# Norms transposed by DMA in a two-layer hybrid decoder on eight cores

## The diff under test

- The second norm of each stage and the first norm of layer 1 are no longer transposed on TensorE. VectorE scales a chunk and multiplies it by the gain (`hb_g`, the gain held in all partitions in `gB`), and a transposing DMA issued by ScalarE writes it to hT (`h_move`). TensorE waits for these DMAs instead. The second norm has eight buffers, the first norm of layer 1 four.
- The folded `w_out` of sequence 0 is stored in DRAM, and sequence 1 loads it instead of folding.
- The tap loads go in pieces of 16 and 15 rows in place of 31.
- At the start x chunks 4 to 15 are issued by GpSimd and not by SyncE, the small parameters come earlier, and the first stage's fold and output weights are loaded once all of the convolution's input (y) is in place. The last quarter of y is moved ahead of the first Toeplitz blocks there.
- The first ring loads wait for the last gating product, and the first load of `wd` for the last transposing DMA of the second norm.

```diff
+    wo_d = nc.dram_tensor("wo_scratch", [L, 128, 8 * D], BF16).ap()
+
     top = nc.sbuf_top
...
     act = alloc("act", [128, 6, S], BF16, rA())
+    gB = alloc("gB", [128, D], F32, rD(8192))
+    c = rD()
+    hb_more = [alloc("hbm%d" % i, [128, D], BF16, c) for i in range(4)]
     c = rD()
...
     d_wo = Count(nc, "dma_wo", values, 16 * 3)
+    d_wf = [Count(nc, "dma_wfold%d" % i, values, 16) for i in range(2)]
     d_p = [Count(nc, "dma_p%d" % i, values, 16 * (16 if i < NJ - 1 else 8)) for i in range(NJ)]
...
     d_ring = [Count(nc, "dma_ring%d" % i, values, 32) for i in range(NRING)]
     def hb_of(tag, tc):
+        if tag[0] == 2:
+            return (hb_main + hb_more)[tc % 8]
         return hb_edge[tc % 2] if edge(tag) else hb_main[tc % 4]
...
+    def by_dma(tag):
+        return tag[0] == 2 or tag[0] == 1 and tag[2] > 0
+
+    def hb_ring(tag):
+        return 8 if tag[0] == 2 else 4
+
     def hb_on_act(tag, tc):
-        return tc % 2 == 1 if tag[0] == 1 else tc % 4 == 3
+        return tc % 2 == 1
...
         for c4 in (2 * i, 2 * i + 1):
-            e.dma_start(out=wlF[32 * c4:32 * c4 + CW, :, :],
-                        in_=conv_w_d[:, :, c4 * NG:(c4 + 1) * NG].rearrange("l k g -> k l g")).then_inc(d_wl[i].sem, 16)
+            for k0, k1 in ((0, 16), (16, CW)):
+                e.dma_start(out=wlF[32 * c4 + k0:32 * c4 + k1, :, :],
+                            in_=conv_w_d[:, k0:k1, c4 * NG:(c4 + 1) * NG].rearrange("l k g -> k l g")).then_inc(
+                    d_wl[i].sem, 16)
+
+    def x_load(e, s, tc):
+        e.dma_start(out=x[:, tc, :], in_=x_d[s, tc * 128:(tc + 1) * 128, :]).then_inc((d_x if s else d_x0)[tc].up(s), 16)
...
             j, q = tc // 4, tc % 4
-            e.wait_ge(dv_.sem, dv_.at("bank", "T", (1, s, l), tc))
+            if not by_dma((1, s, l)):
+                e.wait_ge(dv_.sem, dv_.at("bank", "T", (1, s, l), tc))
+            elif q == 0:
+                for i in range(tc, tc + 4):
+                    e.wait_ge(d_h[i % 8].sem, d_h[i % 8].at((1, s, l), i))
             for h, nm in enumerate(("a", "g")):
...
                 if j == 0:
-                    e.wait_ge(ac_.sem, ac_.at("bank", "wc", s, l, 1, 1))
+                    if s == 0:
+                        e.wait_ge(ac_.sem, ac_.at("bank", "wc", s, l, 1, 1))
+                    else:
+                        e.wait_ge(d_wf[1].sem, d_wf[1].at(s, l))
             for h in range(2):
...
             if f == 0:
-                e.wait_ge(dv_.sem, dv_.at("bank", "T", (2, s, l), 4 * j + 3))
+                for i in range(4 * j, 4 * j + 4):
+                    e.wait_ge(d_h[i % 8].sem, d_h[i % 8].at((2, s, l), i))
             for t, nm in enumerate(("gate", "up")):
...
                 ag(s, l, tc)
-                if tc + lead < NTC:
+                if tc + lead < NTC and not by_dma(t1):
                     norm_tr(t1, tc + lead)
...
                     ya_tr(s, l, tc // 4 + 1)
-                if tc >= 3:
-                    norm_tr(t2, tc - 3)
             nx = next_of(s, l)
...
                             gate_up(s, l, f, j)
-                            if f == 0 and j == 0:
-                                norm_tr(t2, 13)
-                            if f == 0 and j == 1:
-                                norm_tr(t2, 14)
-                                norm_tr(t2, 15)
                     for tc in range(NTC):
...
                                 down(s, l, ci, slot - 4)
-                            if nx is not None and slot >= 16 - lead_of(*nx):
+                            if nx is not None and nx[1] == 0 and slot >= 16 - lead_of(*nx):
                                 norm_tr((1,) + nx, slot - 16 + lead_of(*nx))
...
                 BK.free("dve", "T", tag, tc), 1)
+
+        def hb_g(tag, tc):
+            if tc == 0:
+                e.wait_ge(d_g.sem, d_g.at(tag))
+            n = hb_ring(tag)
+            if tc >= n:
+                e.wait_ge(d_h[(tc - n) % 8].sem, d_h[(tc - n) % 8].at(tag, tc - n))
+            e.wait_ge(gp_.sem, gp_.at("rstd", tag, tc))
+            e.scalar_tensor_tensor(out=hb_of(tag, tc)[:], in0=x[:, tc, :], scalar=rsd[:, tag[0], tc:tc + 1], in1=gB[:],
+                                   op0=ALU.mult, op1=ALU.mult).then_inc(dv_.up("hb", tag, tc), 1)
...
                     final(s - 1, 12 + tc)
-                if tc + lead < NTC:
+                if by_dma(t1) and tc < 2:
+                    hb_g(t1, 14 + tc)
+                if tc + lead < NTC and not by_dma(t1):
                     norm_put(t1, tc + lead)
...
                     ln_a(s, l, tc // 4 + 2)
-                if tc >= 3:
-                    norm_put(t2, tc - 3)
+                if tc >= 2:
+                    hb_g(t2, tc - 2)
+            hb_g(t2, 14)
+            hb_g(t2, 15)
             nx = next_of(s, l)
...
                 for f, j in order:
+                    if s == 0 and f == 0 and j == 0:
+                        e.wait_ge(d_wf[0].sem, d_wf[0].at(s, l))
                     e.wait_ge(ac_.sem, ac_.at("bank", "gate", s, l, f, j))
...
                     n += 1
-                    if f == 0 and j == 0:
-                        norm_put(t2, 13)
-                    if f == 0 and j == 1:
-                        norm_put(t2, 14)
-                        norm_put(t2, 15)
                     if ci == LASTC:
...
                             final(s, slot - 5)
-                        if nx is not None and slot >= 16 - lead_of(*nx):
+                        if l + 1 < L and slot >= 6:
+                            hb_g((1,) + nx, slot - 6)
+                        if nx is not None and nx[1] == 0 and slot >= 16 - lead_of(*nx):
                             norm_put((1,) + nx, slot - 16 + lead_of(*nx))
...
                             add_x(tc, h, "dn", s, l, ci, tc, h)
+                        if l + 1 < L:
+                            hb_g((1,) + nx, tc - 2)
                         if l + 1 == L and (tc == 12 or nx is None):
...
                     e.wait_ge(ac_.sem, ac_.at("sq", tag, tc - 1))
+            elif tag[0] == 2:
+                rest = hb_of(tag, tc)[:]
+                if tc >= 8:
+                    e.wait_ge(d_h[tc % 8].sem, d_h[tc % 8].at(tag, tc - 8))
+            elif by_dma(tag):
+                rest = hbB[:]
+                if tc > 0:
+                    e.wait_ge(ac_.sem, ac_.at("sq", tag, tc - 1))
             else:
...
             square((1, s, l + 1) if l + 1 < L else (3, s, 0), tc)
+
+        def h_move(tag, tc):
+            j, q = tc // 4, tc % 4
+            e.wait_ge(dv_.sem, dv_.at("hb", tag, tc))
+            e.dma_start(out=hT[:, j, :, q * 128:(q + 1) * 128], in_=hb_of(tag, tc)[:], transpose=True).then_inc(
+                d_h[tc % 8].up(tag, tc), 16)
...
                 sig(s, l, tc)
-                if l > 0 and tc == 0:
-                    hb_act(t1, 15)
+                if by_dma(t1) and tc < 3:
+                    h_move(t1, 13 + tc)
                 if l == 0:
...
                     prep_s(s, l)
-                    if not late_fold(s, l):
+                    if s == 0 and not late_fold(s, l):
                         prep_w(s, l)
-            if not late_fold(s, l):
+            if s == 0 and not late_fold(s, l):
                 fold_w(s, l)
...
                 square(t2, tc)
-                if tc > 0 and hb_on_act(t2, tc - 1):
-                    hb_act(t2, tc - 1)
+                if tc >= 3:
+                    h_move(t2, tc - 3)
                 if tc in (4, 8):
...
                     ya_put(s, l, tc // 4 + 1)
-            hb_act(t2, 15)
+            for tc in range(13, NTC - 1):
+                h_move(t2, tc)
             nx = next_of(s, l)
...
                     n += 1
+                    if n == 1:
+                        h_move(t2, NTC - 1)
                     if l + 1 < L and s == 0 and 4 <= n - 1 < 28:
...
                             last_square(s, l, slot - 4)
-                        if l + 1 < L and slot >= 5 and hb_on_act((1,) + nx, slot - 5):
-                            hb_act((1,) + nx, slot - 5)
+                        if l + 1 < L and slot >= 7:
+                            h_move((1,) + nx, slot - 7)
                         if l + 1 == L and nx is not None and slot >= 9:
...
                 last_square(s, l, tc)
-                if l + 1 < L and tc < 15 and hb_on_act((1,) + nx, tc - 1):
-                    hb_act((1,) + nx, tc - 1)
+                if l + 1 < L:
+                    h_move((1,) + nx, tc - 3)
     def gpsimd_engine(e):
...
+        def load_g(tag):
+            src = norm1_g_d if tag[0] == 1 else norm2_g_d
+            e.dma_start(out=gB[:], in_=src[tag[2]].partition_broadcast(128)).then_inc(d_g.up(tag), 16)
+
         def load_ring(s, l, fp):
...
         e.tensor_copy(out=identb[:], in_=identF[:]).then_inc(gp_.up("identb"), 1)
+        for tc in range(4, NTC):
+            x_load(e, 0, tc)
         e.memset(stg[1][:].rearrange("p g s t -> p (g s t)").bitcast(F32), 0.0).then_inc(gp_.up("stg1"), 1)
```

(57 more changed lines are left out.)

## The computation

```python
D_MODEL = 1024; BATCH = 16; SEQ = 2048; DEPTH = 2
D_A = 384; D_B = 384; D_C = 256; CONV_WIDTH = 31; CHUNK = 128; D_FF = 2816

def reference(x, ...):                       # x: (16, 2048, 1024) float32
    for l in range(DEPTH):
        h = rms_norm(x, norm1_g[l])
        z = h @ w_in[l]                      # 1792 columns
        za, zb, zc = split(z, (768, 768, 256))
        ya = conformer_conv(za, ...) @ w_pw[l]     # GLU, causal conv of 31 taps, LayerNorm, silu
        yb = spatial_gating(zb, ...)         # GELU, LayerNorm(v), causal 128x128 mixing in chunks, u * s
        yc = multiscale_pool(zc, ...)        # trailing means of 2, 4, 8, 16, minus the token, w_pool, scale
        x = x + concatenate([ya, yb, yc]) @ w_out[l]
        h = rms_norm(x, norm2_g[l])
        gate, up = split(h @ w_gate_up[l], 2)
        x = x + (silu(gate) * up) @ w_down[l]
    return rms_norm(x, final_g)
```

## Where the time went without the edit

| What | Value |
|---|---|
| Time, median of 3 runs | 2785.76 us (2785.35 to 2802.95) |
| The profiled execution | 2786.89 us, span 2785.3 us |
| Span of the eight cores | 2778.1 to 2785.3 us |
| Granted TensorE clock, mean of each core | 0.985 to 0.988 |
| PE / DVE / ACT / POOL busy | 2702.5 (97%) / 1191.0 (43%) / 773.8 (28%) / 562.5 (20%) us |
| PE share of the chain that ended last | 93% |
| DVE copy of one transposed chunk to hT, 128x1024 bf16 | 1216 ns |
| ACT square of one chunk | 1055 ns |
| POOL, the two steps to the reciprocal root | 236 and 584 ns |
| POOL scaling of one chunk | 2909 ns |

### One profiled run, no edit

The page is one execution under the profiler, slowest core; times in us unless marked ns, Lnnn a source line. Parts: engine busy times, 40 slices in busy tenths (PEclk is TensorE's granted clock), DMA queues, the critical chain, the costliest instruction groups (busy, mean ns, idle before and its releaser), DMA issues.

```text
span 2785.3 us, 41607 instructions; the slowest of 8 cores (2778.1 to 2785.3 us)
## 1 busy us (share of the span) xinstructions
PE 2702.5 (97%) x14838; PEld 1351.6 (49%) x14838; DVE 1191.0 (43%) x1935; ACT 773.8 (28%) x1298; POOL 562.5 (20%) x684
## 2 busy tenths in 40 slices
PE   5799999999999999999989999999999999999998
PEld 3465444444565544444446554444445654444443
DVE  4547331324536613233464752332344573323146
ACT  3435633011434510111253441011033362010103
POOL 5406200000511700000152260000023152000001
PEclk9889999999999999999999999999999999999999
DMA  6937435220053652321373564222103371232202
GB/s 168 196 92 127 88 65 91 39 31 16 9 106 78 98 72 38 46 38 16 106 188 85 101 85 60 39 31 38 16 16 58 101 117 17 31 53 34 36 16 121
DMA packets 232571, 192.31 MB, mean 69 GB/s; under 512 B 79736, under 2 KB 189876, under 8 KB 232116
## 3 DMA queue, kind: packets, MB, share of 16 engines
q0 software_dynamic: 129984, 94.91, 24.2%
q1 hardware_dynamic: 99066, 88.39, 11.5%
q10 hardware_dynamic: 3322, 6.35, 0.7%
HBM read 233.89 MB, written 30.93 MB: 95 GB/s over the span
## 4 chain that ended last, share of the span: by engine, by line
PE 93%; DMA 2%; issue 1%; POOL 1%; SPq 1%; ACT 1%; DVE 0%; ACTq 0%; POOLq 0%; DVEq 0%
PE bank L327 77%; PE bank L474 7%; PE bank L337 2%; PE bank L398 2%; PE bank L419 2%; PE bank L418 2%; SPq L299 1%; DMA wlF<-conv_w 1%; POOL hb L1138 1%; DMA pbuf<-yst 1%; DMA out<-ost 0%; PE bank L458 0%; POOL rsd L1120 0%; PE bank L509 0%; ACT hb L877 0%
## 5 line engine op out<-in xcount | busy, mean ns | idle before, releaser
L327 PE MATMUL bank<-hT,ring 128*128 128x512 bf16 x5632 | 1226.7, 379 | 0.0
L327 PEld LDWEIGHTS bank<-hT,ring 128*128 128x128 bf16 x5632 | 549.7, 98 | 656.4
L832 DVE TENSOR_TENSOR act<-t,bank 128x512 bf16<-128x512 f32 x352 | 241.9, 687 | 930.4 <-PE bank L327 902.2
L327 PE MATMUL bank<-wd,act 128*128 128x512 bf16 x2816 | 621.0, 380 | 3.3 <-DVE act L832 3.3
L707 DVE TENSOR_TENSOR x_sb<-x_sb,bank 128x512 f32<-128x512 f32 x640 | 437.0, 686 | 320.9 <-PE bank L327 251.2
L1094 ACT ACTIVATE t<-bank 128x512 f32<-128x512 f32 x352 | 209.3, 595 | 1299.5 <-PE bank L327 1299.3
L327 PEld LDWEIGHTS bank<-wd,act 128*128 128x128 bf16 x2816 | 276.0, 98 | 337.3 <-issue 7.4
L1180 POOL DMA_DIRECT2D ring<-w_gate_up x88 | 77.5, 891 | 813.0 <-PE bank L327 811.5
L474 PE MATMUL bank<-w_out_sb,hT 128*128 128x512 bf16 x1024 | 230.2, 379 | 0.0
L1138 POOL TENSOR_SCALAR hb<-x_sb,rsd 128x1024 bf16<-128x1024 f32 x70 | 203.7, 2909 | 12.3 <-POOL rsd L1120 11.3
L327 PE MATMUL bank<-w_ag,hT 128*128 128x384 bf16 x1024 | 180.9, 335 | 0.1
(11 more groups left out here) (129 smaller groups left out, 1557.2 us busy)
## 6 DMA issues: line engine op xcount, KB each, us to landing
ring<-w_gate_up POOLq DMA_DIRECT2D x88, 512.0 KB, 7.7
toe<-toe_scratch SPq DMA_DIRECT2D x96, 256.0 KB, 2.8
wd<-w_down POOLq DMA_DIRECT2D x12, 1536.0 KB, 12.4
x_sb<-x SPq DMA_DIRECT2D x32, 512.0 KB, 12.0
out<-ost SPq DMA_DIRECT2D x32, 512.0 KB, 2.8
w_ag<-w_in POOLq DMA_DIRECT2D x4, 1536.0 KB, 24.0
w_uvz<-w_in POOLq DMA_DIRECT2D x8, 768.0 KB, 16.3
toe_scratch<-stg ACTq DMA_DIRECT2D x4, 1536.0 KB, 10.3
```

Source lines behind the costliest of these rows:

```text
L327: ins = e.matmul(out, a, b, start=(n == 0), stop=(n == len(pairs) - 1))
L832: e.tensor_tensor(out=act[:, f - f0, j * NT:(j + 1) * NT], in0=tt_[n % 2][:], in1=bank[BK("up", s, l, f, j)][:], op=ALU.mult).then_inc(BK. ...
```

## Forecast, written ahead of the run

TensorE, busy for 97% of the span, was taken to bound the kernel. The sum was 2785.8 - 43 (transposes) - 11 (fold) - 12 (taps) - 6 (output weights behind y) + 6 (given back) = 2720 us, range 2697 to 2768 us.

## Measured

The kernel now needs 1.1% less time.

The changed kernel took 2762.1 us (median of 4, 2760.9 to 2762.5). Its ratio to the kernel before is 0.9892 with a 95% interval of 0.9867 to 0.9918, which is 23 to 37 us faster; the two medians lie 24 us apart. The time lies inside the forecast's range, but the gain, 24 us by the medians and 30 us by the ratio, is less than half of the 66 us forecast.

What follows compares the result with a forecast made beforehand.

Steps and rivals of the forecast that it cites:

- the term for what the transposing DMAs give back: Second norm's end: last chunk's scaling, about 4 us, then its transposing DMA; 1.5 us for each of four stages, 6 us.
- the last quarter of hT: Gate and up projections: wanted after three pairs, 10.4 us, by when the last transposing DMA just fits.
- double the landing: Second norm's end: beside the ring loads a transposing DMA may take twice a plain 256 KB load's 2.8 us.
- The rival: Second norms: DMA holds its queue 5.5 us per 3.5 us projection; 108 us lost, about 2820 us; slower over 1%: 0.13.
- What came off TensorE: Norms: 96 transposed chunks at 0.45 us, 43 us; second sequence: fold and eleven transposes, twice, about 11 us.
- The start: First stage: shorter wait for taps, 12 us; first output weights behind y, so shorter wait for convolution's input, 6 us.

## Review

### Why the forecast of 2720 us was half wrong

**The main cause.** The kernel came out 24 us faster by the medians, 30 us by the ratio, where 66 us had been forecast. Most of the missing gain was given back because the transposing DMAs were issued from ScalarE's in-order queue while large loads filled the DMA engines. The longest issue took 11.1 us, and ScalarE's silu waited behind it. TensorE waited for that silu, 18.7 us in four waits in the output projections; with the loads moved it was 3.9 us, and with SyncE issuing there was no such wait. The granted clock over the output projections was 0.93 to 0.97 where it had been 1.00. With these DMAs issued by SyncE instead, the kernel took 2740.8 us; with ScalarE still issuing but GpSimd's large loads moved behind them, 2731.4 to 2736.2 us, a ratio of 0.9802 to the kernel before in place of 0.9892, which is 25 us. The 4.4 us that TensorE waited once in the input projection of stage 2 did not come back with these edits: there the moves of y end last as soon as the held issue is gone (4.8 us with the loads moved, 9.3 us with SyncE issuing, 6.9 us with both).

**The step that failed** is the term for what the transposing DMAs give back, 1.5 us for each of four stages, 6 us in the sum. With all transposes back on TensorE and the rest of the change kept, the kernel had a ratio of 0.9940, so the DMAs brought 13 us and not 43 - 6 = 37: about 30 us were given back, with some 11 us of error either way. The forecast looked for the cost of the transposing DMAs where TensorE reads their result, in the last quarter of hT, and found slack. That slack was real: no wait of TensorE for a transposing DMA appears in the changed kernel. The cost stood at the issuer. ScalarE makes the silu of the convolution's output between two squares of the second norm, and TensorE reads it within the same projection; nothing in the sum charged for the time in which the DMA is issued. Besides, the forecast weighed the ring loads only as something that could double the landing. A whole first output projection took 71.7 us from first to last start, against 63.6 before and 57.0 with SyncE issuing.

**The rival was near, but at another place.** It named a DMA that holds its queue for 5.5 us at every chunk, so that hT falls behind. The median issue took 1.25 us, and the median DMA landed after 2.8 us, the time of a plain load of the same 256 KB. The long ones, 3 to 11 us, came in bunches in which other transfers kept the DMA engines busy (a share of 0.79 to 0.89 over the output projections, where it had been 0.63 to 0.73 before).

**What came off TensorE, 43 us for the transposes and 11 us for the fold, was sized about rightly.** An output projection without its 13 transposed chunks took 57.0 us in place of 62.4 with SyncE issuing, where TensorE had no wait in it, or 0.42 us for each chunk against the 0.45 counted. From the ratio of 0.9940 with the transposes on TensorE to 0.9802, with the holds mostly taken away by moving the loads, is 1.4% or 38 us (about 10 either way), against the forecast's 37. Folding in every stage cost 15 us more (2777.1 against 2762.1), against 11 forecast.

**The start: the mechanism was right, the size was not.** The taps were waited for 14.2 us in place of 25.4, as much as was counted, and the convolution began 17.1 us earlier (125.95 against 143.09). But the first output projection began only 10.7 us earlier (214.62 against 225.35), where 12 us for the taps and 6 us for the convolution's input had been counted: waits of 3.6 us for Toeplitz blocks and 1.6 us for ScalarE came in behind. Half-clock stretches in the same part may add to them; that was not isolated. Start and fold together brought 17 us (9 to 25) of the 29 forecast, with the transposes left on TensorE; that is the second part of the missing gain.

**The clock adds to each wait.** In stage 2's projection TensorE waited 3.15 us, and the 43 matmuls behind took 11.13 us, where 64 of the same projection took 13.98 us at full clock, which makes 9.4 for 43: 1.7 us more. The mean granted clock of the slowest core fell from 0.985 to 0.979. As the clock has two levels, that is 2 x (1 - 0.985) x 2785 = 84 us at 1.2 GHz before and 2 x (1 - 0.979) x 2759 = 116 us after, and half of the difference, 16 us, is lost pace at most, as for a part of that time TensorE stood still. With the loads moved the slowest core's clock was 0.985 again. The Trainium skill, TensorE: Matmul & The Clock Gate, What's actually happening, says that activity releases the throttle and that idle TensorE falls to 1.2 GHz; the rows agree as far as they show the fall behind such waits (a clock of 0.84 over the 11 us of those 43 matmuls, 1.00 over the 4.5 us up to them, the wait included), and a clock of 1.00 in the projections of stages 2 and 3 once the waits were gone.

The Trainium skill, DMA: Bandwidth & Descriptors, Issuing engines are not separate DMA queues, says that DMAs started by ScalarE, SyncE and GpSimd run on the same 16 DMA engines, and that the issue takes a time "usually small relative to the DMA itself". The first half is what the moved loads show: GpSimd's loads slowed ScalarE's issues. The second does not hold in this case: the median issue took 1.25 us and the median DMA landed in 2.8 us, and the longest issue took 11.1 us. Here the measurement decides.

**What the forecast also left out is the moves of y.** With both edits the kernel took 2730 us, 10 us above the forecast's sum, and there TensorE waited 11.1 us behind these moves in stages 2 to 4 (6.9, 0.5 and 3.7), against 4.0 us before (1.4, 1.2 and 1.4). The moves take about as long as before, and the work that hid them has become shorter. That the transposes' removal alone uncovers them is argued from these waits; no run changed the moves.

What stays open: which loads stretch an issue most. The ring loads do, as moving them shows, and the store of the folded weights does not, as a kernel without it still had an issue of 11.07 us. The start's missing 7 us are open too.

### What to carry to other kernels

A DMA costs twice: where its result is awaited, and in the queue that issues it. Before a DMA is put on a computing engine, list what that engine does next for the bottleneck engine, and which large loads are in flight then. If the issue can't go to an idle queue, move the loads: here that alone was worth as much as the other queue. Look also at what the new queue carries, for the hold goes along. And list what the removed work used to hide: here the moves of y came to the surface.

### What the runs showed of the hardware

- The issue of a transposing DMA of 128x1024 bf16 from SBUF to SBUF took 1.25 us in quiet stretches, up to 11.1 us with large loads in flight, on ScalarE's queue; on SyncE's 1.23 us and up to 9.6 us. The DMAs issued by ScalarE ended 2.7 us after issue at best and 19.8 us at worst.
- 96 such DMAs brought ScalarE's queue from 3,322 packets to 104,758, 1,057 for each, and from 0.7% to 6.0% of the DMA engines' time. The Trainium skill, Advanced Engine Details and Errata, X-Bar Transpose (TRN2), says that transposing DMAs are as fast as regular ones: the median landing of 2.8 us beside 2.9 us for a plain load of 256 KB from DRAM agrees.
- With the tap loads in pieces of 16 and 15 rows and 4 x chunks behind them on SyncE's queue in place of 12, the wait for the taps fell from 25.4 to 14.2 us. Which of the two did it was not isolated.
